# A hybrid attention and gating block on eight cores: the warm-up of the matrix engine made of 12 zero products in bf16 in place of 19 transposes of the identity

### What is the reference?

```python
h = rms_norm(x, norm_mix_pre)
z = h @ w_in                         # q 8x64 | k 2x64 | v 2x64 | u 512 | gate v 512
q, k = apply_rope(q), apply_rope(k)
a_out = window_sink_attention(q, k, v, sinks)          # chunks of 64, window 128
g = gelu(z[..., 768:])
s_out = spatial_gating(g[..., :512], g[..., 512:], ln_g, ln_b, sgu_w, sgu_b)
mix = concat([rms_norm(a_out), rms_norm(s_out)]) @ w_out
x = x + rms_norm(mix)
f = (silu(h2 @ w_gate) * (h2 @ w_up)) @ w_down         # h2 = rms_norm(x), width 2816
return x + rms_norm(f)
```

### What does the change do?

Twelve products of a tile of zeros in bf16 (128 x 128 by 128 x 512) into T7 take the place of the 19 transposes. The tile `blank` is new, is written by a memset that is now VectorE's first instruction, and has its own semaphore. TensorE waits for that semaphore before the products and for the constants after them. `blank` lies at 212.5 KB, where `aO1` is written later.

```diff
+    blank = at("blank", 212.5, [HALF], BF16)
...
+    blank_set = sem("blank_set")
...
+            e.memset(blank[:, :], 0.0).then_inc(blank_set, 1)
             x_lo(0)
             kv_lo(0)
             x_lo(1)
...
+            e.wait_ge(blank_set, 1)
+            for _ in range(12):
+                e.matmul(T7[:, :], blank[:, 0:P], blank[:, :], start=True, stop=True)
             e.wait_ge(pool_consts, 4)
-            for _ in range(19):
-                e.transpose(T7[:, 0:P], ident[:, :], ident[:, :])
 
             for k in range(KD):
                 z_step(KVZ, 0, 2 * KVW, (0, 1, HALO), k)
```

### Where does the old version spend its time?

One profiled execution on the slowest core, in us unless ns is written; L12 is line 12 of the kernel. 1 busy time (PEld: TensorE's weight loads), 2 busy tenths in 40 slices (PEclk: granted clock), 3 DMA queues, 4 the chain that ended last, 5 costly groups with the idle time before them and its releaser, 6 DMA issues.

```text
span 278.1 us, 3612 instructions; the slowest of 8 cores (276.8 to 278.1 us)
## 1 busy us (share of the span) xinstructions
PE 267.8 (96%) x1376; PEld 222.8 (80%) x1376; DVE 170.9 (61%) x236; ACT 146.8 (53%) x246; POOL 17.7 (6%) x40
## 2 busy tenths in 40 slices
PE   7889999999999999999999999999999999999990
PEld 7778878887888888888888888888888888888880
DVE  2786988799987666555664655565566276560303
ACT  5785469877726964554544553545445354630000
POOL 2002000213041200000000000000000000000101
PEclk9999999999999999999999999999999999999998
DMA  6999999870727488566567647656656657500012
GB/s 152 299 335 334 335 294 303 299 221 26 213 91 221 158 275 213 193 171 207 160 190 191 217 151 197 190 163 207 181 197 161 216 159 220 154 0 0 14 63 75
DMA packets 15745, 51.78 MB, mean 186 GB/s; under 512 B 2160, under 2 KB 2288, under 8 KB 15728
## 3 DMA queue, kind: packets, MB, share of 16 engines
q1 hardware_dynamic: 15568, 51.29, 61.3%
q10 hardware_dynamic: 160, 0.26, 0.3%
HBM read 50.50 MB, written 1.05 MB: 185 GB/s over the span
## 4 chain that ended last, share of the span: by engine, by line
PE 92%; DMA 4%; SPq 1%; DVEq 0%; ACT 0%; issue 0%; POOLq 0%; POOL 0%; DVE 0%
PE V L906 12%; PE V L908 11%; PE V L907 11%; PE S L906 10%; PE S L908 10%; PE S L907 10%; PE Z L908 6%; PE Z L906 6%; PE Z L907 6%; DMA w_raw<-kv_weights 4%; PE KH L1100 1%; PE T L1100 1%; PE T L1001 1%; PE V L1011 1%; DVEq L221 0%; SPq L237 0%
## 5 line engine op out<-in xcount | busy, mean ns | idle before, releaser
L625 DVE TENSOR_TENSOR w_lo<-w_raw,w_hi 128x1024 fp32r<-128x1024 f32 x77 | 93.1, 1222 | 54.6 <-ACT w_hi L367 54.6
L367 ACT ACTIVATE w_hi<-w_raw 128x1024 fp32r<-128x1024 f32 x77 | 80.5, 1061 | 52.3 <-PE V L908 33.8
L906 PE MATMUL S<-w_hi,h2T_hi 128*128 128x512 f32 x96 | 38.1, 397 | 0.0
L908 PE MATMUL S<-w_hi,h2T_lo 128*128 128x512 f32 x96 | 37.5, 390 | 0.0
L907 PE MATMUL S<-w_lo,h2T_hi 128*128 128x512 f32 x96 | 37.4, 389 | 0.0
L906 PE MATMUL V<-w_hi,h2T_hi 128*128 128x512 f32 x80 | 31.1, 389 | 0.0
L907 PE MATMUL V<-w_lo,h2T_hi 128*128 128x512 f32 x80 | 31.1, 389 | 0.0
L908 PE MATMUL V<-w_hi,h2T_lo 128*128 128x512 f32 x80 | 31.1, 389 | 0.0
L906 PEld LDWEIGHTS S<-w_hi,h2T_hi 128*128 128x128 f32 x96 | 18.0, 188 | 4.0 <-issue 0.3
L908 PEld LDWEIGHTS S<-w_hi,h2T_lo 128*128 128x128 f32 x96 | 18.0, 188 | 3.9
L907 PEld LDWEIGHTS S<-w_lo,h2T_hi 128*128 128x128 f32 x96 | 18.1, 188 | 3.5
(11 more groups left out here) (221 smaller groups left out, 446.6 us busy)
## 6 DMA issues: line engine op xcount, KB each, us to landing
w_raw<-weights SPq DMA_DIRECT2D x86, 512.0 KB, 4.1
w_raw<-kv_weights SPq DMA_DIRECT2D x4, 256.0 KB, 7.2
xtok<-x_tok SPq DMA_DIRECT2D x2, 512.0 KB, 16.0
xrest<-x_rest SPq DMA_DIRECT2D x3, 320.0 KB, 7.9
postm<-post_mix SPq DMA_DIRECT2D x1, 512.0 KB, 15.9
postf<-post_ffn SPq DMA_DIRECT2D x1, 512.0 KB, 17.8
out<-y SPq DMA_DIRECT2D x2, 256.0 KB, 2.1
xfirst<-x_first SPq DMA_DIRECT2D x1, 332.0 KB, 3.8
```

What stands on the lines that cost most here:

```text
L367: ins = e.activation(w_hi[s][:, :], w_raw[s][:, :], ACT.Copy)
L625: e.tensor_tensor(w_lo[s][:, :], w_raw[s][:, :], w_hi[s][:, :].bitcast(F32), ALU.subtract).then_inc(w_split, 1)
L906: e.matmul(out_ap, lhi, rhi, start=start, stop=False)
L908: return e.matmul(out_ap, llo, rhi, start=False, stop=stop)
```

### How fast was the old version?

| | |
|---|---|
| timed runs, us | 279.46, 299.95, 300.11 |
| profiled execution: its own time, us | 280.19 |
| its span on the slowest core (core 2), us | 278.1 |
| spans of the 8 cores, us | 276.8 to 278.1 |
| mean granted TensorE clock of the cores | 0.993 to 0.996 |
| PE busy | 267.8 us (96%) |
| DVE, ACT, POOL busy | 61%, 53%, 6% |
| chain that ended last | PE 92%, DMA 4% |

### Did it help?

The edit cost 7.4% of the run time.

In the first comparison the changed kernel took 299.9 to 320.05 us in six timed executions (median 300.2) and the kernel before 279.45 to 300.38 us in six (279.45, 279.46, and four near 300). The ratio on record is 1.0736 with a 95% interval of 1.069 to 1.0782: slower. This number can only be understood with one fact: in some executions a pair of neighbouring cores is granted a lower clock for a long spell, and of the 14 executions looked at here only two, both of the unchanged kernel, had no such spell. The 1.0736 is the mean of two executions of the changed kernel, 299.9 and 300.12 us, in which cores of both dies (cores 0 to 3 and 4 to 7) had a spell, over the mean of those two of the unchanged kernel, 279.45 and 279.46 us, which had none.

What follows compares the result with a forecast made beforehand. The kernel was taken as bound by TensorE, its first 15 us by key and value weight transfers. Nothing removed and 0 to 0.2 us added left the undisturbed time, 279.5 us, with a range of 278.6 to 281.0 us.

Steps and rivals of the forecast that it cites:

- the sum of 0 to 0.2 us: Whole kernel: nothing removed from the path, 0 to 0.2 us added by the new warm-up; an earlier start gives nothing back.
- the undisturbed 279.5 us: Whole kernel: time of a run as before the change, taken as the forecast, with 0.95 for within 2%.
- 0.03 to slower by over 2%: Whole kernel: the chance given to a slower end, beside 0.02 for faster by over 2%.
- the first 15 us are bound by the transfers of the key and value weights: Kernel start: one transfer from 4.02 to 14.84 us sets the chain; TensorE idles 0.99 us until 9.31, 1.28 until 15.42.
- a delayed first product is taken up: After the warm-up: first real product at the latest 0.8 us late, absorbed by the idle 0.99 us before 9.31.
- the start moves from 1.52 to about 1.1 us: Warm-up: zero products start at an estimated 1.1 us; the transposes waited for GpSimd until 1.52.
- TensorE begins at half its pace: Warm-up: twelve products take 2.8 us at later pace, up to 5.5 at half; end 3.9 to 6.6 us, likeliest near 5.4.
- The rival of the prediction: Key and value stage: 72 products at half pace, about 6 us more, 285.8 us; slower by over 2% got 0.03.
- full pace right behind a pause: Key and value stage before the change: products at full pace after a pause of up to 1.28 us, evidence against half pace.

### Why was the prediction right or wrong?

**The outcome.** The changed kernel was measured at 300.2 us against the forecast of 279.5 with a range of 278.6 to 281.0, and at a ratio of 1.0736. The main cause of the longer time is neither work nor waiting that the new warm-up adds: it is a spell of about 160 us, from 12.7 to 172.8 us, in which a pair of cores was granted a clock of 0.81. In it products of 512 columns start 0.262 us apart in place of 0.227, which makes 21 us, and the cores of the pair spanned 298 us where the cores outside spanned 276 to 278. The trace shows this for one execution; in all eight of the changed kernel in that comparison some pair had a span of 297 us or more at a lower mean clock. Of the six of the unchanged one, four took about 300 us and are counted as such by their time. Executions with a spell took the same time with either kernel, 299.75 to 300.38 us unchanged and 299.9 to 300.34 changed, apart from one of 320.05 in which two pairs had a mean clock of 0.81 over the whole span. The ratio of 1.0736 comes from two unchanged executions without a spell against changed ones with one.

**That the change brings the spells on did not show again.** In three further comparisons the changed kernel gave ratios of 1.000 (0.999 to 1.0009), 0.9992 (0.9981 to 1.0004) and 0.9995 (0.9978 to 1.0012). It had a spell in 2 of 36 executions, the unchanged kernel in 11 of 100. With the warm-up taken out altogether a spell still came in 1 of 24 executions, and with a warm-up of 24 products in 1 of 7. In the first comparison 12 of 14 executions had a spell; if these 12 fall at random on the 14, the two that stay free are both of the unchanged kernel in 15 of 91 cases (6 x 5 / (14 x 13)). One comparison in six would look so without any cause. The interval of 1.069 to 1.0782 doesn't hold this doubt. That the first comparison was chance is so argued from these counts and not shown.

**What stays open.** The comparison in which spells were frequent was not met again, so whether there the zero products raised their share, say from two thirds to nearly all, isn't settled. What makes one chip or moment prone to spells wasn't found either. Apart from the 8 of 8 against 4 of 6 of the first comparison, nothing in the runs supports that the change does it; nothing excludes it for the chip and the moment of the first comparison.

**The step that failed** was the choice of the base to which the sum of 0 to 0.2 us was added, and so of the likeliest time. The prediction took the undisturbed 279.5 us and gave 0.03 to slower by over 2%, while two of the three known times of the unchanged kernel were 300 us. The profile read was of an execution without a spell, so the largest term, 21 us, was in no row of it, only in the three times, and the sum put it at nothing. As a forecast of the measured time, the range should have spoken of both; as a forecast of what the change does to an execution without a spell, it was near, with ratios of 0.9992 to 1.000 in the three later comparisons.

**The steps that held, as to the mechanism.**

- That the first 15 us are bound by the transfers of the key and value weights, and that a delayed first product is taken up: with no warm-up the first products start 0.21 us apart until about 8 us, and yet the mean span of the cores without a spell grew by only 0.29 us (277.12 against 276.83), and on another chip by 0.25 us (277.42 against 277.17). With 24 products the first real product of the slowest core started at 9.14 us, over 3 us late, and the mean span grew by 0.76 us.
- That the start moves from 1.52 to about 1.1 us: it was 1.19.
- That TensorE begins at half its pace, so that the twelve products take more than the 2.8 us at full pace: they took 4.1 to 5.3 us over the eight cores, ending at 5.3 to 6.5 us; 5.4 was foreseen as likeliest, 6.6 at the latest. The rows behind it, 424 ns for a transpose of the warm-up against 272 later, say 1.6 times and not twice; the half pace is seen in the starts of the products, 0.21 us apart without a warm-up against 0.12 later.
- The sum, 0 to 0.2 us added: the mean spans of the cores without a spell were 276.83 us with the change and 276.84 before it on one chip, 277.17 and 277.23 on the next, 277.26 and 277.21 on the last.

**The rival of the prediction,** that zero products don't count as work and the key and value stage runs at half pace for about 6 us, is not what happened: behind 12 zero products the real ones start 0.12 us apart (6.37, 6.49, 6.61 us on core 2), as they do behind the transposes; on core 3 they reach that pace at about 7 us. A small piece of it is in the trace. On core 4, after 1.83 us of idle time up to 9.34 us, products first started 0.12 us apart, then 0.21 apart from 10.8 us on, and the clock was granted at 0.50, the lower level of 1.2 GHz, in the stretch from 11 to 14 us. So full pace right behind a pause, which the prediction held against this rival, doesn't rule out a later drop:

```profile
10.00:11.00 1.00, 1.00 (x10) 0.91 0.95 294
11.00:14.00 3.00, 3.00 (x16) 0.50 1.00 299
14.00:15.00 1.00, 1.00 (x10) 0.89 0.93 287
```

The columns are us, length, PE busy and its products, granted clock, DMA share and GB/s. That core spanned 277.8 us, 1.1 to 1.7 us over the other three of its die. The unchanged kernel may well have such drops too: in one of its executions cores 0 and 1 had mean clocks of 0.987 and 0.986, as core 4 has 0.986 here, and spans of 278.5 and 278.2 us. A core outside a spell with a mean clock of 0.988 or less is found in 14 of 100 executions of the unchanged kernel and in 5 of 44 of the changed one, which shows no rise with the zero products.

The Trainium skill, "TensorE: Matmul & The Clock Gate", Part 1 (The HAM clock gate), says that the throttled clock is the default and that activity releases it. By that rule the first products of any kernel run at the lower level; the trace without a warm-up agrees, with 0.21 us from product to product at first and 0.12 later. The same part describes a limiter at 13/16 of the clock for a whole die, which stays while the load lasts. The level agrees with the 0.81 of the trace. The rest doesn't agree here, and the measurement decides: cores 2 and 3 alone were in the spell while the other two of their die were granted 1.00, the spell ended at 172.8 us with the load unchanged, and most executions on the later chips had no spell at all, at the same load.

### What carries over to other kernels?

When a program's times fall into two groups, as 279.46 and 299.95, 300.11 here, the forecast has to say which group it speaks of and give the other a chance of its own, and a ratio between a handful of executions says little until the spans and clocks of all cores are laid side by side. Cores that run the same instructions are their own control: compare a disturbed core with an undisturbed one of the same execution before looking for a cause in the code. A warm-up ahead of a stage that is bound by transfers is worth little: here 0.2 to 0.3 us of 277, whether it is made of transposes or of zero products.

### What did the runs show of the hardware?

- The spells of lower clock come to a pair of neighbouring cores at once (0 and 1, 2 and 3, 4 and 5, 6 and 7), never to one of a pair, in all 23 executions with a spell for which the cores are recorded: one pair alone in ten of them, both pairs of one die (cores 0 to 3 or 4 to 7) in ten, other sets in three. They came with each of the four kernels run. Most cost 20 to 21 us on the span, some 40 (316 to 318 us, mean clock 0.81 over the whole span), a few something else (286 and 306 us for two pairs in one execution, 311 in another).
- In the spell the products slow less than the clock: starts 0.262 us apart at a granted 0.81 against 0.227 at 1.00 are 15% more, where the clock alone would give 0.227 / 0.81 = 0.280 us, 23% more. The price of a spell has to be read from the spacing of the products.
- Their share differs much from one comparison to the next: 12 of 14 executions of the two kernels in the first, 10 of 54 in the second, 1 of 35 and 2 of 47 in the last two.
- The granted clock is recorded as 1.00 in the first microseconds of every core, also where the start-to-start times of the products show half pace. Core 0 of the kernel without a warm-up, in the columns of the last stretches above:

```profile
5.00:8.00 3.00, 2.67 (x12) 1.00 0.87 221
8.00:9.00 1.00, 0.98 (x8) 1.00 0.98 308
```

Twelve products in the 2.67 us in which PE is busy are 0.22 us for each, at a recorded 1.00. For the start of a kernel the spacing of the products is the row to trust.
